# Router logits of the output stage: weights as the stationary side, contraction slices on four column groups, a small product to add them

## What was changed

The router's product swaps its sides. Before, the transposed rows (128 tokens) were stationary and the weights (16 columns) moved. Now the weights, padded with zeros to 32 columns (`rwide`), are stationary, and the 128 token columns move. Slice k writes the 32 output partitions of group k % 4, so that two slices accumulate in each group. ScalarE copies the 128x128 result out of PSUM (`logit_parts`), and a product with a folding matrix (`fold2`, four identities one above the other) adds the four groups and turns the result back to tokens by experts (`router_sum`). VectorE copies the logits from there. Three semaphores elsewhere are shared with others instead of having their own; that part of the diff is left out here.

```diff
             def back(t):
...
                     pe.wait_ge(sem("h2T"), t)
+                    pe.wait_ge(sem("lcopy"), t)
...
             def router(t):
                 s = t % 2
                 pe.wait_ge(sem("h2T"), t + 1)
                 if t >= 1:
-                    pe.wait_ge(sem("lcopy"), t)
+                    pe.wait_ge(sem("lparts"), t)
                 for k in range(KD):
-                    last = mm(ps[1][:, 0:E_N], h2T[s][:, k, :], rw[:, k, :], start=(k == 0), stop=(k == KD - 1))
+                    rows = slice(BL * (k % NB), BL * (k % NB + 1))
+                    last = mm(ps[1][rows, 0:P], rwide[:, k, :], h2T[s][:, k, :], start=(k < NB), stop=(k >= KD - NB))
                 last.then_inc(sem("logit"), 1)
+
+            def router_sum(t):
+                pe.wait_ge(sem("lparts"), t + 1)
+                mm(ps[6][:, 0:E_N], lparts[t % 2], fold2[:, 0:E_N], start=True, stop=True).then_inc(sem("lsum"), 1)
...
                 if t >= 3:
-                    pe.wait_ge(sem("lcopy"), t - 2)
+                    pe.wait_ge(sem("lparts"), t - 2)
...
                 last.then_inc(sem("mps"), 1)
+                if t >= 2:
+                    router_sum(t - 2)
             for t in range(NL - 2, NL):
                 back(t)
                 router(t)
+                router_sum(t)
...
+            def logit_parts(t):
+                act.wait_ge(sem("logit"), t + 1)
+                if t >= 2:
+                    act.wait_ge(sem("lsum"), t - 1)
+                a(lparts[t % 2], ps[1][:, 0:P], ACT.Copy).then_inc(sem("lparts"), 1)
+
             front(0)
             for t in range(NL + 2):
                 if t < NL:
                     mix_t(t)
                 if t >= 2:
                     h2_t(t - 2)
+                    logit_parts(t - 2)
                 if t + 1 < NL:
                     front(t + 1)
                 if 1 <= t <= NL:
                     back_sum(t - 1)
                     back_x2(t - 1)
...
         def dve_tail(dve, link):
...
+            v.memset(rwide[:, :, E_N:BL], 0.0)
+            v.tensor_copy(rwide[:, :, 0:E_N], rw[:])
+            link(v.tensor_tensor(fold2, ident[:, 0:BL], ident[:, BL:2 * BL], ALU.add))
+            for q in range(2, NB):
+                link(v.tensor_tensor(fold2, fold2, ident[:, q * BL:(q + 1) * BL], ALU.add))
...
                 if t >= 2:
-                    dve.wait_ge(sem("logit"), t - 1)
+                    dve.wait_ge(sem("lsum"), t - 1)
                     o = ORD[t - 2]
-                    v.tensor_copy(aff[:, o % 4 * 2 + o // 4, :], ps[1][:, 0:E_N]).then_inc(sem("lcopy"), 1)
+                    v.tensor_copy(aff[:, o % 4 * 2 + o // 4, :], ps[6][:, 0:E_N]).then_inc(sem("lcopy"), 1)
```

More of the change, by code:

```diff
@@ L887, in hybrid_block @@
         lmax = take(NL)
+        rwide = take(KD * BL).rearrange("p (k n) -> p k n", k=KD)
+        lparts = [take(P) for _ in range(2)]
+        fold2 = take(BL)
         at[0] = 0
@@ L1669, in _ @@
             p.affine_select(out=kbc[CTX1], in_=kbc[CTX1], compare_op=ALU.is_ge, fill=0.0, base=-1, pattern=lower,
-                            channel_multiplier=0).then_inc(sem("blk_pool"), 1)
+                            channel_multiplier=0).then_inc(sem("c1"), 1)
             pool_scan(pool)
@@ L2022, in _ @@
                     act.wait_ge(sem("blk_dve"), 1)
-                    a(yo_f, yo_f, ACT.Exp).then_inc(sem("blk_exp"), 1)
+                    a(yo_f, yo_f, ACT.Exp).then_inc(sem("g_act"), 1)
             act.wait_ge(sem("loaded"), 16 * (11 + len(BY_DVE)))
@@ L2228, in _ @@
             v.tensor_scalar(flat(yo_f), flat(yo_f), 0.0, None, ALU.min).then_inc(sem("blk_dve"), 1)
-            dve.wait_ge(sem("blk_exp"), 1)
+            dve.wait_ge(sem("g_act"), 8)
             link(slots(lambda pp, d, back: v.tensor_tensor(
                 yo4[pp, d], yo4[pp, d], b32[pp, d][:, ::back].unsqueeze(2).to_broadcast([pp.stop - pp.start, BL, BL]), ALU.mult)))
-            dve.wait_ge(sem("blk_pool"), 1)
+            dve.wait_ge(sem("c1"), N_C1 + 1)
             ins = slots(lambda pp, d, back: v.tensor_tensor(
```

## The program it belongs to

```python
m_ctx, m_lat = hybrid_mixer(h_ctx, h_lat, ...)            # ends in the product with w_out
x = x + mod_lat[2] * rms_norm(m_lat, norm_g[l, 1])
h_lat = modulate(rms_norm(x, norm_g[l, 2]), mod_lat[3], mod_lat[4])
y_lat = ec_moe(h_lat, router_w[l], ...)

def ec_moe(h, router_w, ...):                             # h: (1, 1024, 1024), router_w: (1024, 16)
    aff = softmax(einsum("btd,de->bte", h, router_w))
    gate, idx = lax.top_k(swapaxes(aff, 1, 2), cap)
    ...
```

## The kernel as it stood

| what | value |
|---|---|
| time, median of 3 runs | 1433.03 us (1431.32 to 1433.33) |
| the profiled execution: its own time | 1431.9 us |
| the profiled execution: span of the trace | 1428.7 us |
| TensorE matmul busy | 1269.7 us (89%) |
| VectorE busy | 781.5 us (55%) |
| ScalarE busy | 468.5 us (33%) |
| router products L1022, 128 records | 16.9 us busy |
| product with w_out L1043, 256 records | 115.6 us busy |
| output stage, from the chain | about 815 to 995 us |

### Its profile

How to read it: one execution, slowest core, us unless ns; L and a number is a source line. 1 busy time by engine, 2 the same in 40 slices (tenths; PEclk the granted TensorE clock), 3 DMA queues, 4 the chain that set the end, 5 groups by cost and what they waited for, 6 DMA issues and landing times.

```text
span 1428.7 us, 13894 instructions
## 1 busy us (share of the span) xinstructions
PE 1269.7 (89%) x5034; PEld 751.1 (53%) x5034; DVE 781.5 (55%) x1105; ACT 468.5 (33%) x1103; POOL 230.2 (16%) x207
## 2 busy tenths in 40 slices
PE   5998999899999999889999789896089999999993
PEld 3454544445545555789899744454034444444441
DVE  5298898796947777487777545653900010010015
ACT  6245525432111114576667424342010101101122
POOL 0013201111000000255555100000010110110111
PEclk9999999999999999999999889997589999999996
DMA  9516263353142442555656634433669999999967
GB/s 365 131 47 212 86 190 114 111 169 124 45 147 57 88 93 61 148 156 181 188 187 189 245 110 177 177 133 123 230 209 346 331 338 338 325 339 339 327 229 171
DMA packets 207529, 270.64 MB, mean 189 GB/s; under 512 B 75053, under 2 KB 124198, under 8 KB 207462
## 3 DMA queue, kind: packets, MB, share of 16 engines
q1 hardware_dynamic: 187118, 210.97, 45.2%
q0 software_dynamic: 14272, 52.43, 12.2%
q10 hardware_dynamic: 6072, 6.35, 1.3%
HBM read 217.75 MB, written 51.97 MB: 189 GB/s over the span
## 4 chain that ended last, share of the span: by engine, by line
PE 57%; DMA 13%; DVE 13%; ACT 9%; issue 4%; SPq 2%; POOL 0%; POOLq 0%; DVEq 0%; ACTq 0%
PE ps L1826 24%; PE ps L1080 13%; PE ps L1099 6%; DMA arena<-g_dram 5%; DVE arena L2179 3%; PE ps L389 3%; DMA arena<-zt_dram 2%; PE ps L1043 2%; DMA y_dram<-arena 2%; DMA arena<-ada_w 2%; ACT arena L526 2%; PE ps L1779 1%; PE ps L1736 1%; ACT arena L535 1%; DVE arena L582 1%
## 5 line engine op out<-in xcount | busy, mean ns | idle before, releaser
L1826 PE MATMUL ps<-arena 128*128 128x512 f32 (+1 forms) x1072 | 424.8, 553 | 0.0
L1826 PEld LDWEIGHTS ps<-arena 128*128 128x128 f32 x1072 | 202.6, 191 | 202.5 <-issue 197.5
L1080 PE MATMUL ps<-arena 128*128 128x512 f32 x512 | 227.2, 597 | 1.4 <-ACT arena L1202 1.4
L2179 DVE SCALAR_TENSOR_TENSOR arena<-arena,taps 128x1024 f32<-128x1024 f32 x160 | 216.0, 1350 | 5.5
L1080 PEld LDWEIGHTS ps<-arena 128*128 128x128 f32 x512 | 96.7, 192 | 117.0 <-issue 115.0
L389 PE MATMUL ps<-arena 128*128 128x128 f32 x1080 | 134.2, 279 | 18.3 <-DVE arena L606 15.0
L389 PEld LDWEIGHTS ps<-arena 128*128 128x128 f32 x1080 | 129.5, 194 | 24.4 <-DVE arena L606 18.0
L1365 DVE TENSOR_TENSOR arena<-arena,ps 128x512 f32<-128x512 f32 x16 | 11.0, 688 | 224.4 <-PE ps L1080 224.4
L1043 PE MATMUL ps<-arena 128*128 128x512 f32 x256 | 115.6, 606 | 4.6 <-ACT arena L1151 4.6
L1099 PE MATMUL ps<-arena 128*128 128x512 f32 x256 | 113.2, 595 | 0.0
L1043 PEld LDWEIGHTS ps<-arena 128*128 128x128 f32 x256 | 48.3, 193 | 62.5 <-issue 55.8
(11 more groups left out here) (302 smaller groups left out, 1618.1 us busy)
## 6 DMA issues: line engine op xcount, KB each, us to landing
arena<-exp_w_gate SPq DMA_DIRECT2D x16, 2048.0 KB, 11.1
arena<-exp_w_up SPq DMA_DIRECT2D x16, 2048.0 KB, 9.7
arena<-exp_w_down SPq DMA_DIRECT2D x16, 2048.0 KB, 10.9
arena<-ada_w POOLq DMA_DIRECT2D x16, 1024.0 KB, 6.6
arena<-w_in SPq DMA_DIRECT2D x28, 512.0 KB, 5.0
arena<-ada_w SPq DMA_DIRECT2D x4, 2048.0 KB, 19.7
arena<-x SPq DMA_DIRECT2D x16, 512.0 KB, 6.7
arena<-g_dram SPq DMA_DIRECT2D x16, 512.0 KB, 4.8
```

The costliest lines, as they stand in the source:

```text
L1080: last = mm(ps[gu_bank[s] + j][:], xsT[s][:, k, :], ew[s][j][:, k, :], start=(k == 0), stop=(k == KD - 1))
L1826: last = mm(ps[3 * (m % 2) + gi][:, 0:w], wring[(m + 1) % NW][:, k, :], hT[:, k, o:o + w], start=(k == 0), stop=(k == KD - 1))
L2179: ins = v.scalar_tensor_tensor(accg, cin_l[ci % 2][:, j // 3:j // 3 + GR, j % 3:j % 3 + GW], tp[:, j:j + 1], accg, ALU.mult, ALU.add)
```

## Measured

The edit cost 2.2% of the run time.

The changed kernel took 1463.36 us (median of 4 runs, 1461.39 to 1466.79) against 1433.18 us of the kernel before (4 runs): a ratio of 1.0215, 95% interval 1.0187 to 1.0243. The change costs 30 us.

A forecast was written before the change was run, and what follows sets the result against it. TensorE and the ScalarE-VectorE chain were taken as nearly balanced, with the new copy's place in ScalarE's list deciding. Delays of 26.5 us gave 1459.5 us; a possible half clock (1477 us) lifted the point to 1463 us, range 1453 to 1480.

The forecast's parts named there:

- The hold of ScalarE: Output stage: the new copy, awaiting the router, delays ScalarE's front from 4.2 to 8.7 us; five turns cost 22.5 us.
- The half clock: TensorE, idle over 6 us a turn, restarts slowly: up to 3.5 us more each, 1477 us; chance a bit under half.
- Setup and last tiles: VectorE's setup adds about 1 us; the last two tiles, holding ScalarE and needing copy and sum, about 3 us.
- the plain terms: Output stage: 22.5 us for five turns, about 1 for setup, about 3 for the last two tiles: 26.5 us, 1459.5 us.
- The way to a faster kernel: Output stage: held ScalarE work had slack, only the shorter router counts: about 1428 us; chance of faster 0.04.

## Afterwards

### Why the prediction was right

The main cause of the 30 us is one place in ScalarE's list: the new copy of the router's result stands ahead of the work that the next tile waits for. With that copy moved behind the sums, and all else of the change kept, the kernel took 1432.53 us, ratio 0.9999 to before. With a wait for the router at that place alone, and nothing else of the change, the kernel before took 1473.29 instead of 1433.14 us.

**The hold of ScalarE.** Forecast: ScalarE's front, its work on the next tile, begins 8.7 instead of 4.2 us after the first half of the product with w_out, as it stands behind the router and the copy: 4.5 us a turn, 22.5 us over five. Measured at full clock: 7.95 us after it. With six unused products put into TensorE's gap, so that only the hold is left, a turn took 23.27 against 19.05 us: 4.2 us a turn, 21 us over five. The start came 0.75 us earlier than forecast, as the router took 0.64 us where about 1 was estimated and the copy 0.28 us where 0.6 was. The mean start before was earlier too, 3.7 us: it varied with the landing of the loads, and the turn that was read, 19.5 us, was one of the longer ones. The forecast left these loads out of the chain of a turn, though the chain of the kernel before ran through five of them (32.9 us together); behind the hold they no longer set the pace. The Trainium skill ("TensorE: Matmul & The Clock Gate", section "Architectural detail: the array is 16× 32×32, not 1× 128×128") says of ScalarE that its queue is strictly first in, first out. The trace agrees: in one turn of the changed kernel the front's input was ready at 898.82 us, and the front began at 904.97, behind the copy.

**The half clock.** TensorE, idle for 6 us a turn, might come back at half clock: forecast with a chance of a bit less than half and at up to 3.5 us a turn. It came in every one of the five turns, but cheaper: 24.52 - 23.27 = 1.25 us, 6 us in all (5.6 us in time, 1462.25 us for the change against 1456.61 with the gap filled). This is the term that was mis-sized. It had been taken in part from the stage's first tile, where the first 4 us of the product ran at a granted clock of 0.50 and it took 16.09 us, 2.1 more than the next tile's 14.00. Behind the gaps of 6 us the product's first half lost little (7.03 to 8.34 us instead of 7.13). Most of the 1.25 us, about 1.1, are the transposes ahead of it: the product began 3.4 us after they did, in the mean, where it is 2.33 us at full clock. The Trainium skill ("TensorE: Matmul & The Clock Gate", section "Part 1: The HAM clock gate") describes two states, 1.2 GHz and 2.4 GHz. The rows agree: eight transposes took 1.97 us at a granted clock of 0.50 and 1.09 us at 1.00.

**Setup and last tiles.** Forecast 1 us for preparing the padded weights and the folding matrix on VectorE, and 3 us for the last two tiles. Measured 0.9 and 2.9 us; in a second profile of the changed kernel the last two tiles cost only 1.2 us.

**The sum.** Forecast 26.5 us for the plain terms and 44 us with the full price of the clock, put together as 1463 us. Measured 1463.36 us: 21 + 6 + 0.9 + 2.9 = 31 us by the traces. The point lay so near because two errors nearly cancelled: the hold came 1.5 us smaller, and the clock's term, put in at about 3.5 us by its chance, cost 6. That is partly luck.

**The way to a faster kernel.** About 1428 us was the forecast if the held ScalarE work had slack and only the shorter router counted. Neither held: the held work had no slack, and with the copy moved, where nothing is held, the shorter router still gained nothing, since TensorE's waits for the next tile grew from 6.5 to 12.9 us over six tiles. The path there goes through the loads, VectorE and ScalarE.

### What to carry to other kernels

An engine that works through a list in order makes everything behind an instruction wait for that instruction's input. So a new step that takes its data from late in the turn belongs behind the work that the next turn needs, however short it is: 0.28 us of copy cost 21 us by its place. Before an engine's work is shortened, look whether the chain of a turn runs through it at all; and when an engine is made to idle, count what it pays at its start again as well.

### What the runs showed of the hardware

Weights as the stationary side, with 32 columns on each of four column groups, bring the eight f32 products that make up 128x1024 by 1024x16 from 1.85 to 0.64 us at full clock, a factor of 2.9, and to 1.08 us at half clock. How much of it is the swap and how much the groups wasn't tried. The Trainium skill ("TensorEngine Tiling (Array Packing)", section "When to Use Tiling") lists the swap together with column tiling for a moving side of up to 64 columns. The trace agrees as far as TensorE goes.

In the tile loop of the kernel with the copy moved, TensorE came back at full clock behind waits of 1.69 to 2.49 us (1.09 us for the eight transposes), and at half clock behind the one wait of 2.71 us (1.97 us, granted clock 0.50). In the changed kernel it came back at half clock behind all five gaps of about 6.05 us. Products that nobody needs, in those gaps, gave back 5.6 us of time.
